# Out_proj of a Mamba-2 mixer in high and low halves (float32r), with the product's halves side by side

**Profile.** One profiled execution on the slowest core, in us unless ns is written; L12 is line 12 of the kernel. 1 busy time (PEld: TensorE's weight loads), 2 busy tenths in 40 slices (PEclk: granted clock), 3 DMA queues, 4 the chain that ended last, 5 costly groups with the idle time before them and its releaser, 6 DMA issues.

```text
span 635.4 us, 10377 instructions; the slowest of 8 cores (633.0 to 635.4 us)
## 1 busy us (share of the span) xinstructions
PE 617.9 (97%) x3993; PEld 563.9 (89%) x3993; DVE 386.4 (61%) x874; ACT 300.9 (47%) x644; POOL 14.0 (2%) x30
## 2 busy tenths in 40 slices
PE   6999999999999999999999999999999999999995
PEld 5798889898988889899899999999999789999951
DVE  3778977768696966500687788775565833423322
ACT  4558665565647462400675555455463422322221
POOL 0000000000000000000300000000022000000000
PEclk8999999999999999999999999999999999999998
DMA  8826535252515252668276666669769929988940
GB/s 229 296 87 187 129 104 153 100 181 64 200 43 190 66 167 67 200 205 256 92 257 223 216 200 207 224 224 276 231 200 305 322 74 316 289 301 293 294 157 18
DMA packets 38091, 121.42 MB, mean 191 GB/s; under 512 B 4536, under 2 KB 9050, under 8 KB 38042
## 3 DMA queue, kind: packets, MB, share of 16 engines
q1 hardware_dynamic: 33674, 116.49, 56.4%
q10 hardware_dynamic: 4368, 4.26, 3.0%
HBM read 120.43 MB, written 0.31 MB: 190 GB/s over the span
## 4 chain that ended last, share of the span: by engine, by line
PE 88%; DVE 6%; ACT 3%; DMA 1%; issue 1%; SPq 0%; POOL 0%; DVEq 0%; POOLq 0%
PE ps L698 11%; PE ps L486 11%; PE ps L254 9%; PE ps L248 7%; PE ps L247 6%; PE ps L246 6%; PE ps L517 5%; PE ps L426 4%; PE ps L499 4%; PE ps L704 3%; PE ps L627 2%; PE ps L518 2%; PE ps L500 2%; PE ps L546 2%; PE ps L350 1%; PE ps L332 1%
## 5 line engine op out<-in xcount | busy, mean ns | idle before, releaser
L246 PE MATMUL ps<-hs,whi 128*128 128x512 f32 x192 | 78.2, 407 | 0.0
L248 PE MATMUL ps<-hs,wlo 128*128 128x512 f32 x192 | 75.4, 393 | 0.0
L247 PE MATMUL ps<-hs,whi 128*128 128x512 f32 x192 | 75.2, 392 | 0.0
L1174 DVE SCALAR_TENSOR_TENSOR cacc<-xbc,par,cacc 128x511 f32<-128x511 f32 (+3 forms) x96 | 63.9, 666 | 6.2 <-ACT cacc L812 3.9
L254 PE MATMUL ps<-hw,raw 128*128 128x194 f32 (+1 forms) x384 | 65.8, 328 | 0.0
L254 PEld LDWEIGHTS ps<-hw,raw 128*128 128x128 f32 x384 | 64.0, 189 | 0.6
L486 PE MATMUL ps<-hs,raw 128*128 128x194 f32 x304 | 52.4, 328 | 1.0 <-ACT hs L957 0.9
L486 PEld LDWEIGHTS ps<-hs,raw 128*128 128x128 f32 x304 | 50.3, 190 | 1.6 <-ACT hs L957 1.5
L517 PE MATMUL ps<-f,dhi 128*128 128x384 f32 x176 | 50.4, 360 | 0.2 <-DVE dlo L1396 0.2
L518 PE MATMUL ps<-f,dlo 128*128 128x192 f32 x176 | 44.1, 251 | 0.0
L246 PEld LDWEIGHTS ps<-hs,whi 128*128 128x128 f32 x192 | 36.4, 190 | 8.2 <-issue 0.8
(11 more groups left out here) (266 smaller groups left out, 1197.9 us busy)
## 6 DMA issues: line engine op xcount, KB each, us to landing
raw<-in_slabs SPq DMA_DIRECT2D x132, 512.0 KB, 5.8
more<-in_slabs SPq DMA_DIRECT2D x50, 512.0 KB, 5.5
further<-in_slabs SPq DMA_DIRECT2D x34, 512.0 KB, 6.3
csb<-cs_scratch ACTq DMA_DIRECT2D x8, 514.0 KB, 5.1
h<-in_x SPq DMA_DIRECT2D x8, 256.0 KB, 9.0
par<-in_par SPq DMA_DIRECT2D x1, 306.0 KB, 10.2
rows<-in_rows SPq DMA_DIRECT2D x1, 256.0 KB
out<-down SPq DMA_DIRECT2D x2, 128.0 KB, 2.3
```

The lines of the kernel that those rows point to most:

```text
L246: pe.matmul(ps[:, bank, :], wh, k.hs[:, c, 0, :], start=(c == 0), stop=False)
L247: pe.matmul(ps[:, bank, :], wh, k.hs[:, c, 1, :], start=False, stop=False)
L248: return pe.matmul(ps[:, bank, :], wl, k.hs[:, c, 0, :], start=False, stop=(c == KT - 1))
L1174: ins = dve.scalar_tensor_tensor(out=dst, in0=src, scalar=col(k, "a_conv", (3 - s) * 32 + tile), in1=dst, op0=ALU.mult, op1=ALU.add)
```

**Old kernel.**

- median of 2 runs: 636.54 us (636.09 to 636.99)
- the profiled execution: 637.14 us
- its span on the slowest core (core 0): 635.4 us
- spans of the eight cores: 633.0 to 635.4 us
- granted TensorE clock, mean of a core: 0.993 to 0.998
- PE busy: 617.9 us (97%)
- DVE, ACT busy: 386.4 us, 300.9 us
- DMA: 121.42 MB, 191 GB/s

**Reference program.**

```python
    yg = (y.reshape(b, L, D_INNER) * silu(z)).reshape(b, L, N_SSM_GROUPS, -1)
    yg = yg * lax.rsqrt(jnp.mean(yg * yg, axis=-1, keepdims=True) + EPS)
    y = yg.reshape(b, L, D_INNER) * gate_w
    mix = y @ out_proj                      # (512, 2048) @ (2048, 1024)
h = h + rmsnorm(mix, a_norm_post[i])
...
ffn = conv_ffn(rmsnorm(h, f_norm_pre[i]), ...)
```

**Patch.** Slab kk = 0 and slabs kk = 4 to 15 of out_proj, 13 of 16, are multiplied in halves; kk = 1 to 3 stay float32. ACT's `out_high` copies the slab and the product's tile `yn` to their high halves, DVE's `out_low` makes the low halves, and PE's `out_halves` issues the two float32r matmuls (388 and 194 columns) in place of one float32 matmul of 194 columns. The order of preparing is kk = 0, 4, 5, ..., 15, numbered 0 to 12 by `out_order`; they take turns in the four buffers of halves. `out_high(0)` and `out_low(0)` take the place that `high(G+1, 1)` and `low(G+1, 1)` have in earlier groups; `out_high(4)` stands on ACT behind the last group's decays, `out_low(4)` on DVE behind `add_gate_squares(7)`, ahead of `norm_y(7)`; the rest follow behind the last `gate_rstd` and the last `norm_y`. A raw place of these slabs is free as soon as its low half is made. Each bank's low part is copied by ACT, added by DVE and the sum squared by ACT, as for the down projection. The halves' buffers move behind the in_proj tiles in the memory order.

```diff
 def split_order(n):
+    if OUT0 <= n < U0 and (n == OUT0 or n >= OUT0 + EARLY):
+        return 3 * NG + out_order(n - OUT0)
     return n // GROUP_SLABS * 3 + n % GROUP_SLABS if n < N_IN and n % GROUP_SLABS < 3 else None
+def out_order(kk):
+    return kk - EARLY + 1 if kk else 0
...
+    def out_halves(kk, m, start=False, stop=False):
+        wh, wl = parts(OUT0 + kk, m)
+        pair = k.ynp[out_order(kk) % HALVES]
+        both = pair[:, :, :].rearrange("p s t -> p (s t)")
+        if not stop:
+            pe.matmul(ps[:, m, 0:2 * NU], wh, both, start=start, stop=False)
+        last = pe.matmul(ps[:, m, 0:NU], wl, pair[:, 0, :], start=False, stop=False)
+        return pe.matmul(ps[:, m, 0:2 * NU], wh, both, start=False, stop=True) if stop else last
+    def halves_ready(kk):
+        slab_ready(OUT0 + kk)
+        pe.wait_ge(k.yn_lo_done, out_order(kk) + 1)
...
-    def slab_rows(n, src, width):
-        slab_ready(n)
+    def slab_rows(kk):
+        halves_ready(kk)
         for m in range(KT):
-            last = pe.matmul(ps[:, m, 0:width], weights(n, m), src, start=False, stop=False)
+            last = out_halves(kk, m)
...
+    def out_high(kk):
+        o = out_order(kk)
+        i = 3 * NG + o - HALVES
+        user = i // 3 * GROUP_SLABS + i % 3 if i < 3 * NG else OUT0 + (o - HALVES + EARLY - 1 if o > HALVES else 0)
+        act.wait_ge(k.slab_used, user + 1)
+        place, _, held = PLACES[OUT0 + kk]
+        act.wait_ge(k.raw_loaded[place], 16 * held)
+        act.activation(k.whi[o % HALVES][:, :], k.raw[place], ACT.Copy).then_inc(k.hi_act, 1)
+        act.wait_ge(k.yn_done, kk + 1)
+        act.activation(k.ynp[o % HALVES][:, 0, :], k.yn[:, kk, :], ACT.Copy).then_inc(k.yn_hi_done, 1)
...
         for m in range(KT):
...
-            if t == 0:
-                square(m, ps)
-                continue
             act.activation(k.mix[:, m, 0:width], ps[:, m, width:2 * width], ACT.Copy).then_inc(k.low_copied, 1)
             if m:
                 added_square(m - 1)
-        if t:
-            added_square(KT - 1)
+        added_square(KT - 1)
...
+    def out_low(kk):
+        o = out_order(kk)
+        low_slab(k, dve, OUT0 + kk)
+        dve.wait_ge(k.yn_hi_done, o + 1)
+        dve.tensor_tensor(k.ynp[o % HALVES][:, 1, :], k.yn[:, kk, :], k.ynp[o % HALVES][:, 0, :], ALU.subtract).then_inc(k.yn_lo_done, 1)
...
+    out_low(EARLY)
     norm_y(NG - 1)
+    dve.wait_ge(k.yn_done, OUT_K)
+    for kk in range(EARLY + 1, OUT_K):
+        out_low(kk)
...
+    for m in range(KT):
+        add_low(0, m, NU)
+        if m >= 2:
+            add_post_square(m - 1)
+    dve.wait_ge(k.down_added, KT)
     boundary(0, "a_post", 0, W0, NU)
```

More of the change, by code:

```diff
@@ L416, in pe_program, with tail_rows @@
         in_proj_group(G)
+    def out_halves(kk, m, start=False, stop=False):
[9 more added lines that the diff above has]
+        pe.wait_ge(k.yn_lo_done, out_order(kk) + 1)
     def out_part(kk, *ms):
         for m in ms:
-            last = pe.matmul(ps[:, m, 0:NU], weights(OUT0 + kk, m), k.yn[:, kk, :], start=(kk == 0), stop=False)
-        return last
-    def slab_rows(n, src, width):
-        slab_ready(n)
+            last = (pe.matmul(ps[:, m, 0:NU], weights(OUT0 + kk, m), k.yn[:, kk, :], start=False, stop=False) if kk else
+                    out_halves(kk, m, start=True))
+        return last
+    def slab_rows(kk):
+        halves_ready(kk)
         for m in range(KT):
-            last = pe.matmul(ps[:, m, 0:width], weights(n, m), src, start=False, stop=False)
+            last = out_halves(kk, m)
         last.then_inc(k.slab_used, 1)
-    def tail_rows(n, srcs, width):
+    def tail_rows(kk):
         for j in range(2):
-            slab_ready(n + j)
+            halves_ready(kk + j)
         for m in range(KT):
[L434 to L438, removed]
+            last = out_halves(kk, m)
+            if m == KT - 1:
+                last.then_inc(k.slab_used, 1)
+            out_halves(kk + 1, m, stop=True).then_inc(k.mix_ready if m < KT - 1 else k.slab_used, 1)
     pe.wait_ge(k.xbc_scaled, 4 * NG)
-    for kk in range(EARLY):
+    halves_ready(0)
+    out_part(0, 2)
+    for kk in range(1, EARLY):
         slab_ready(OUT0 + kk)
@@ L463, in pe_program @@
     for kk in range(EARLY, OUT_K - 2):
[L464 to L467, removed]
+        slab_rows(kk)
+    tail_rows(OUT_K - 2)
     def post_squares(t, width):
@@ L548, in query_slab @@
         last.then_inc(k.slab_used, 1)
-    pe.wait_ge(k.down_added, QUERY_BANKS[0] + 2)
+    pe.wait_ge(k.down_added, KT + QUERY_BANKS[0] + 2)
     pe.wait_ge(k.q_h_done, KT)
@@ L900, in in_group @@
             high(G + 1, 1)
+        else:
+            out_high(0)
         if g:
@@ L923, in act_program @@
         in_group(G)
+    out_high(EARLY)
     y_squares(NG - 1)
@@ L926, in act_program @@
     gate_rstd(NG - 1)
+    for kk in range(EARLY + 1, OUT_K):
+        out_high(kk)
     def mix_squares(t, end, width):
-        def square(m, src):
-            act.activation(k.sqs[:, m, 0:width], src[:, m, 0:width], ACT.Square).then_inc(k.bsq_done, 1)
         def added_square(m):
-            act.wait_ge(k.down_added, m + 1)
-            square(m, k.mix)
+            act.wait_ge(k.down_added, KT * t + m + 1)
+            act.activation(k.sqs[:, m, 0:width], k.mix[:, m, 0:width], ACT.Square).then_inc(k.bsq_done, 1)
         for m in range(KT):
@@ L1190, in low @@
             low_slab(k, dve, G * GROUP_SLABS + j)
+        elif j == 1:
+            out_low(0)
+    def out_low(kk):
[3 more added lines that the diff above has]
+        dve.tensor_tensor(k.ynp[o % HALVES][:, 1, :], k.yn[:, kk, :], k.ynp[o % HALVES][:, 0, :], ALU.subtract).then_inc(k.yn_lo_done, 1)
     def dt_steps():
@@ L1357, in scaled @@
         def scaled(c):
[L1358 to L1361, removed]
+            own.done(dve.scalar_tensor_tensor(out=k.mix[:, c, 0:width], in0=k.mix[:, c, 0:width], scalar=col(k, w_post, off + c),
                                               in1=k.rpost[:, 0:width], op0=ALU.mult, op1=ALU.mult))
@@ L1369, in boundary, with add_low, add_post_square @@
                 scaled(c + 1)
-    for m in range(1, KT - 1):
+    def add_low(t, m, width):
+        dve.wait_ge(k.low_copied, KT * t + m + 1)
+        dve.tensor_tensor(k.mix[:, m, 0:width], ps[:, m, 0:width], k.mix[:, m, 0:width], ALU.add).then_inc(k.down_added, 1)
+    def add_post_square(m):
         dve.wait_ge(k.bsq_done, m + 1)
@@ L1445, in dve_program @@
     for m in range(KT):
-        dve.wait_ge(k.low_copied, m + 1)
-        dve.tensor_tensor(k.mix[:, m, 0:NV], ps[:, m, 0:NV], k.mix[:, m, 0:NV], ALU.add).then_inc(k.down_added, 1)
-        dve.wait_ge(k.down_added, m + 1)
+        add_low(1, m, NV)
+        dve.wait_ge(k.down_added, KT + m + 1)
         dve.tensor_scalar(k.apart[:, m, NQ:2 * NQ], k.mix[:, m, NV - NQ:NV], k.wq[:, m:m + 1], None, ALU.mult).then_inc(k.q_part_done, 1)
@@ L1651, in trunk @@
             with ExitStack() as s2:
-                k.whi = [sb(s2, f"whi{s}", [P, DM], F32R) for s in range(HALVES)]
-                k.wlo = [sb(s2, f"wlo{s}", [P, DM], F32R) for s in range(HALVES)]
                 k.hs = sb(s2, "hs", [P, KT, 2, SEQ], F32R)
@@ L1670, in trunk @@
                 k.dskip = sb(s2, "dskip", [P, OUT_K])
+                k.whi = [sb(s2, f"whi{s}", [P, DM], F32R) for s in range(HALVES)]
+                k.wlo = [sb(s2, f"wlo{s}", [P, DM], F32R) for s in range(HALVES)]
+                k.ynp = [sb(s2, f"ynp{i}", [P, 2, NU], F32R) for i in range(HALVES)]
                 with ExitStack() as s3:
@@ L1740, in trunk @@
             "yoff_ready", "y_done")
+        k.yn_hi_done, k.yn_lo_done = sems("yn_hi_done", "yn_lo_done")
         k.gsq_done, k.gsq_added, k.gate_copied, k.gate_sums_ready, k.gate_rstd_done, k.yn_done = sems(
```

**Estimate beforehand.** PE was taken to bound the kernel, busy 617.9 of 635.4 us. Matmuls saving 3.8 us less 1.0 us behind the last matmul gave 2.8 us, so 633.7 us from 636.54, range 632.2 to 636.0 us.

**Outcome.** The edit saved 0.5% of the run time.

| | before | after |
|---|---|---|
| median (27 and 28 runs) | 636.65 us | 633.51 us |
| ratio, 95% interval | | 0.995 (0.9941 to 0.9959) |
| the profiled execution | 637.14 us | 633.31 us |
| spans of the eight cores | 633.0 to 635.4 us | 630.2 to 631.6 us |
| mean granted clock of a core | 0.993 to 0.998 | 0.994 to 0.998 |

The change saves 3.2 us (2.6 to 3.8), 0.5%. The forecast was 633.7 us.

A forecast was written before the change was run, and what follows sets the result against it.

The forecast's parts named there:

- The matmuls: Out_proj on PE: 101 counted blocks drop from 0.328 to 0.291 us each, saving 3.8 us (3.0 to 4.3).
- the page's gap: Skill page's rule for back-to-back matmuls, N/2.4 ns plus 2.5 ns: a pair takes 247 ns, saving 8.2 us; not adopted.
- the load's rule: Skill page's weight load, 107 ns for 128 columns, standing behind the 194 columns: pair 271 ns, saving 5.8 us; not adopted.
- Behind the last matmul: End of out_proj: last bank's copy, add and square put L472 1.1 us behind the matmul, costing 1.0 us (0.8 to 1.75).
- Making the halves: ACT and DVE prepare out_proj's halves: three slabs of PE time, 7.0 us, cover some 2.7 us of latency; cost nothing.
- The SSD groups: Preparing slabs 0 and 4 fits ACT's and DVE's idle times there; `out_low(0)` delays 0.7 to 0.8 us, absorbed; cost nothing.
- `boundary` from SBUF: Scaling after out_proj now reads SBUF in place of PSUM: nothing either way.
- The first: Out_proj bank ends: ACT and DVE lag 1.9 us behind the last matmul; gain 2.0 us, 634.5 us; chance 0.13.
- the fourth: Out_proj bank ends run without ACT/DVE overlap, 1.5 us a bank: 7.4 us more, 641.1 us; chance 0.04.
- The second: Granted clock falls behind the idle time at out_proj's end, costing 1.7 us: 635.4 us; chance 0.08.
- The third: Preparing delays the SSD chain through `out_low(0)` and `out_low(4)`: 1 to 2.8 us of gain lost, 635.6 us; chance 0.08.
- The fifth: Out_proj's back-to-back pairs run at their columns, 0.247 us: 7.3 us saved, 629.2 us; chance 0.05.

The follow-up runs named there:

- experiment 2: Changed kernel with only slab 0 of out_proj in halves, slabs 4 to 15 in float32, new bank ends kept: 637.79 us, ratio 1.0016.
- 3: Changed kernel with only slabs 0 and 10 to 15 of out_proj in halves, slabs 4 to 9 in float32: 635.57 us, ratio 0.9983.
- 5: Changed kernel with the second matmul of each pair (low weights) over 256 columns in place of 194: 634.65 us, ratio 0.9963.
- 6: Changed kernel with the second matmul of each pair (low weights) over 128 columns in place of 194: 634.06 us, ratio 0.9956.
- Number 1: Changed kernel without the low part at the out_proj bank ends: no copy, no add, boundary reads PSUM; 633.02 us, ratio 0.9945.
- experiment 9: Changed kernel with each copy waiting until the slab three turns before is used, in place of four: 635.07 us, ratio 0.996.
- Experiment 4: Changed kernel with each copy waiting until the slab two turns before is used, in place of four: 641.46 us, ratio 1.0086.
- experiment 8: Changed kernel with slab 0's high copy on ACT and low subtraction on DVE each made twice: 633.68 us, ratio 0.9954.
- 7: Changed kernel with the boundary's scaling reading the high part from PSUM, not the sum in SBUF: 634.64 us, ratio 0.9957.
- 10: Experiment 4's kernel with ten useless float32 matmuls on PE ahead of tail_rows, in its long wait: 639.47 us, ratio 1.0032.

**Why the prediction was right, and where it was not.**

The time, 633.51 us, is 0.2 from the forecast. The saving is less close: 2.8 us was forecast, the runs give 3.2 and the lengths 3.08; 0.1 us of the nearness comes from the kernel before, whose median over more runs is 636.65 and not 636.54 us. By its steps:

- **The matmuls, 3.8 us (3.0 to 4.3): 4.08.** Slab 0 gave 0.21 us (predicted 0.2, experiment 2), which leaves 3.87 for slabs 4 to 15 (predicted 3.6), 0.040 us a block: a pair takes 0.289 us, not 0.291, and a float32 block of the old stage, its end included, 31.71/96 = 0.330, not 0.328. So the term was 0.3 us too small. That the price goes with the number of blocks is shown by experiments 2 and 3. Taking the row of the same shapes over the page's gap was right, and the load's rule has the better part of the truth: 5, 6 and the rows of the loads show that a load, and not columns, stands behind the short matmul.
- **Behind the last matmul, 1.0 us (0.8 to 1.75): 0.93,** with L493 1.09 us behind the matmul (predicted 1.1). Experiments 1 and 2 take the cost alone, from both sides: -0.84 us without the low part, and the same gap of 1.09 us when the banks come slower. With the 0.07 us that the up projection then starts later it is 1.0.
- **Making the halves, nothing: shown.** PE has no wait between 272 and 300 us. The cover of 2.0 us at the tail (4.7 less 2.7) is 1.85 by experiment 9. But the sentence behind it, "Were the cover gone, PE would run at DVE's 1.6 us, still under 2.33", was wrong as a price. With the cover gone it is the latency of the chain that PE waits for (ACT's copy of the slab and DVE's two subtractions, one behind the other, some 2.7 us), not the engines' rate; it met two slabs at once in `tail_rows`, and on seven of eight cores it took the clock with it. Experiment 4 made that 7.4 us, where the expectation, written from the same view, had about 2.
- **The SSD groups, nothing: shown.** 11.45 us from the transposes to `y_done`, before and after. The delay of `out_low(0)` was 0.57 us, forecast 0.7 to 0.8; the 1.62 us ahead of `scale_z` took it, and experiment 8 put a second one there for nothing.
- **`boundary` from SBUF, "nothing either way": right for the time, wrong for the instruction.** It takes up to 0.83 us in place of 0.42 beside POOL; 7 shows why, and that PE doesn't wait for it.

**The rivals.** The first (lag at the banks, 1.9 us) and the fourth (a serial loop) fall with the gap of 1.09 us and the bank every 0.573. The second (the clock) didn't happen here: the granted clock is 1.00 from 272 to 310 us. It is real all the same, as 4 and 10 show, behind a gap of 2.77 us, though not on every core. The third falls with 8. The fifth (a pair at its columns, 0.247) falls with the row of 0.289 and with 6, where fewer columns changed nothing.

No experiment is faster than the changed kernel by what its interval resolves. Number 1, which leaves out work, marks what an end of the banks at no cost would bring: 0.9 us in the trace, up to the up projection. More of the slabs kk = 1 to 3 in halves was not tried.

**What to carry to other kernels.**

Price a replaced matmul by a row of the same shapes in the same kernel, and look for what stands behind the short one of a pair: at 194 columns it was the next weight load, so that fewer columns bought nothing. Where halves are prepared ahead, count the cover at the place that wants two slabs at once, and price its loss by the latency of the chain, with the restart on top, and the clock where it falls, never by the rate of the engines that prepare. An add at the end of banks is a fixed latency, paid once (1.0 us here up to the next matmul of use), so it asks for enough blocks in front of it: at 0.040 us a block, some 25 of them.

**What the runs showed of the hardware that was not expected.**

- A DVE scaling of 128x194 with both tensor inputs in SBUF took 0.69 to 0.83 us while POOL added tiles from SBUF, 0.41 to 0.42 us with one input in PSUM; POOL's own adds, 0.53 to 0.60 us before, took 0.60 to 0.71 us.
- A pair of float32r matmuls of 388 and 194 columns takes 0.289 us, with 128 in place of 194 columns the same, with 256 columns 0.297. The loads start 0.108 and 0.180 us apart by turns, with 128 as with 194 columns.
- A wait of PE costs more than its idle time: 0.46 us idle made 0.70 us.
- After 2.77 us of idle time in one piece, with PE busy before, the granted clock fell to 0.50 behind the wait on six of eight cores of one execution, which cost each 1.6 us; on one core it fell within the wait (2.8 us), and on one it didn't fall. With useless matmuls in the wait it fell on none. The gaps of 1.09 us here left it at 1.00.
